# A two-layer hybrid encoder on one core: order of the feed-forward slots, place of the mixer steps, weight remainders on GpSimd, chunk states by scans

**Profiler page.** The page is one execution under the profiler, slowest core; times in us unless marked ns, Lnnn a source line. Parts: engine busy times, 40 slices in busy tenths (PEclk is TensorE's granted clock), DMA queues, the critical chain, the costliest instruction groups (busy, mean ns, idle before and its releaser), DMA issues.

```text
span 3429.1 us, 39998 instructions
## 1 busy us (share of the span) xinstructions
PE 2888.8 (84%) x16272; PEld 2398.8 (70%) x16272; DVE 1892.1 (55%) x2821; ACT 1260.2 (37%) x2014; POOL 0.2 (0%) x4
## 2 busy tenths in 40 slices
PE   7976489889886889979978788998988778789998
PEld 6865369677674668967766566986776566667776
DVE  4544434555656565535565666454566556465565
ACT  4362323344324333334433333334432333232332
POOL 0000000000000000000000000000000000000000
PEclk9985579999988899989989899999999889899999
DMA  4200022111211123211111113221111111322221
GB/s 152 86 1 1 0 68 106 68 55 44 74 50 55 44 86 111 100 56 47 65 65 53 49 56 111 100 86 50 50 62 56 56 50 57 122 74 74 92 86 68
DMA packets 70580, 230.13 MB, mean 67 GB/s; under 512 B 7678, under 2 KB 9854, under 8 KB 70398
## 3 DMA queue, kind: packets, MB, share of 16 engines
q1 hardware_dynamic: 70398, 227.58, 19.2%
HBM read 219.16 MB, written 8.39 MB: 66 GB/s over the span
## 4 chain that ended last, share of the span: by engine, by line
PE 66%; DVE 19%; ACT 9%; issue 5%; DMA 0%; SPq 0%; ACTq 0%; DVEq 0%
PE ps L439 18%; PE ps L441 17%; PE ps L440 17%; DVE wlo L1165 3%; PE ps L582 2%; PE ps L686 2%; ACT whi L799 2%; DVE accv L1246 1%; DVE accv L1248 1%; ACT accv L848 1%; PE ps L640 1%; DVE st L1396 1%; PE ps L572 1%; DVE accg L1265 1%; DVE accv L1267 1%
## 5 line engine op out<-in xcount | busy, mean ns | idle before, releaser
L439 PE MATMUL ps<-hh,wlo 128*128 128x512 f32 x1952 | 800.3, 410 | 24.3 <-DVE hl L1197 11.4
L441 PE MATMUL ps<-hh,whi 128*128 128x512 f32 x1952 | 778.4, 399 | 0.0
L440 PE MATMUL ps<-hl,whi 128*128 128x512 f32 x1952 | 777.0, 398 | 0.0
L1165 DVE TENSOR_TENSOR wlo<-raw,whi 128x1024 fp32r<-128x1024 f32 x388 | 468.5, 1223 | 495.8 <-ACT whi L799 493.2
L799 ACT ACTIVATE whi<-raw 128x1024 fp32r<-128x1024 f32 x388 | 399.8, 1050 | 153.1 <-PE ps L441 152.8
L439 PEld LDWEIGHTS ps<-hh,wlo 128*128 128x128 f32 x1952 | 377.0, 193 | 112.3 <-issue 33.8
L440 PEld LDWEIGHTS ps<-hl,whi 128*128 128x128 f32 x1952 | 376.6, 193 | 84.5 <-issue 5.0
L441 PEld LDWEIGHTS ps<-hh,whi 128*128 128x128 f32 x1952 | 375.4, 192 | 84.9
L439 PE MATMUL ps<-acth,wlo 128*128 128x512 f32 x704 | 316.8, 450 | 132.4 <-DVE x L1273 107.1
L1273 DVE TENSOR_TENSOR x<-x,ps 128x512 f32<-128x512 f32 x352 | 238.5, 686 | 297.0 <-PE ps L441 296.6
L440 PE MATMUL ps<-actl,whi 128*128 128x512 f32 x704 | 301.0, 428 | 0.0
(11 more groups left out here) (199 smaller groups left out, 3432.2 us busy)
## 6 DMA issues: line engine op xcount, KB each, us to landing
raw<-d_w_ffn SPq DMA_DIRECT2D x264, 512.0 KB, 3.2
raw<-d_w_units SPq DMA_DIRECT2D x124, 512.0 KB, 3.6
d_x_out<-x SPq DMA_DIRECT2D x32, 256.0 KB, 5.3
x<-d_x_in SPq DMA_DIRECT2D x3, 2048.0 KB, 12.3
x<-d_x_out SPq DMA_DIRECT2D x2, 2048.0 KB, 11.9
x<-d_x_in SPq DMA_DIRECT2D x8, 256.0 KB, 4.8
w2s<-d_w2p SPq DMA_DIRECT2D x4, 256.0 KB, 3.7
ropec<-d_rope SPq DMA_DIRECT2D x4, 128.0 KB, 3.2
```

The costliest lines, as they stand in the source:

```text
L439: pe.matmul(out, stat[1], mov[0], start=first, stop=False)
L440: pe.matmul(out, stat[0], mov[1], start=False, stop=False)
L441: return pe.matmul(out, stat[0], mov[0], start=False, stop=end)
L1165: dve.tensor_tensor(wlo[:, LO[m], :, :], raw[:, LO[m], :, :], whi[:, HI[m], :, :].bitcast(F32), ALU.subtract).then_inc(lo_ready, 1)
```

**Old kernel.**

| what | us |
|---|---|
| median of 3 runs | 3437.32 (3431.86 to 3443.49) |
| the profiled execution's own time | 3430.87 |
| its span, first to last instruction | 3429.1 |
| TensorE busy | 2888.8 (84%) |
| VectorE busy | 1892.1 (55%) |
| ScalarE busy | 1260.2 (37%) |
| GpSimd busy | 0.2 |

**Computes.**

```python
h = rms_norm(x, norm_mix_g)
proj = h @ w_in                          # 2864 columns: attention, GLA and mLSTM parts
attn = axial_gqa_attention(...)          # 8 heads, 2 key heads, rotary positions
gla  = gla_mixer(...)                    # gated linear attention, both directions, a state per chunk
mls  = mlstm_mixer(...)                  # mLSTM, 4 heads, both directions
x = x + concatenate([attn, gla, mls]) @ w_out
u = centred_dwconv(rms_norm(x, norm_ffn_g) @ w_up, conv_w, conv_b)   # 3 taps along the tokens
gate, val = split(u, 2)                  # 2816 columns each
x = x + (silu(gate) * val) @ w_down
```

**Patch.** The four down-projection slots of a pair no longer follow each other: of the twelve slots of a pair six up and four down slots alternate (`FF_SLOTS`). `rounded_after` says after which slot a gated tile is rounded. ScalarE makes at most one `whi` after each feed-forward slot, and only when the unit that held the buffer has been used up to then (`may_split`, `split_after`). `wlo` is made on GpSimd in the same order. `MIX_STEPS` has a share of time for each step, and `steps_beside` lays them by it over 128 slots, in the last mixed pass over 114, since there the output projection and the last normalisation are put at slot 116 of the feed-forward (`OUT_AT`) and the 16 slots after it. Inside the mixer, TensorE does the query and key transposes and the GLA key transposes one step later than the work they need; the scores of an mLSTM head alternate between two banks; VectorE's division and remainders for a head are cut into more steps. The chunk states are laid with the chunk innermost, ScalarE copies each chunk's own part out of PSUM (`gla_own`, 4 instructions per direction), GpSimd lays out the decays, and two scans per direction on VectorE make the states. The matmuls that read a state (L647 before) therefore read every sixteenth element.

```diff
+FF_SLOTS = []
+for _jj in range(FF_PAIRS + 1):
+    _u = [("up", 2 * _jj, w, h) for w in range(2) for h in range(2)]
+    _v = [("up", 2 * _jj + 1, w, h) for w in range(2) for h in range(2)]
+    _d = [("down", _jj - 1, 0, h) for h in range(SB)]
+    if _jj == 0:
+        FF_SLOTS += _u + _v
+    elif _jj == FF_PAIRS:
+        FF_SLOTS += _d
+    else:
+        FF_SLOTS += [_u[0], _u[1], _u[2], _d[0], _u[3], _d[1], _v[0], _d[2], _v[1], _d[3], _v[2], _v[3]]
...
+OUT_AT = 8 + 12 * (FF_PAIRS - 2)
...
-MIX_STEPS = [("qk", tt) for tt in range(SB + 1)]
-MIX_STEPS += [("att", i) for i in range(N_ATT + 3)]
...
-MIX_SPAN = 126
-def steps_after(slot):
...
+def may_split(m, stage):
+    return m < len(UNITS) and (HI_BEFORE[m] is None or THROUGH[HI_BEFORE[m]] <= stage)
...
+MIX_STEPS = [(("qk", tt), 3.0) for tt in range(SB + 1)]
+MIX_STEPS += [(("att", i), 1.0) for i in range(N_ATT + 3)]
...
+              (("kv", 1, 3), 0.5), (("own", 1), 1.5), (("chain", 1), 2.5)]
+MIX_STEPS += [(("tile", tt), 2.0) for tt in range(SB + 1)]
+MIX_STEPS += [(("gnorm", i), 1.5) for i in range(3)]
+MIX_STEPS += [(("rows", i), 1.5) for i in range(9)]
...
+def steps_beside(span):
+    total, at, out = sum(share for _, share in MIX_STEPS), 0.0, [[] for _ in FF_SLOTS]
+    for step, share in MIX_STEPS:
+        out[int(at / total * span)].append(step)
+        at += share
+    return out
+BESIDE = [None] + [steps_beside(len(FF_SLOTS) - 4)] * (N_PASS - 2) + [steps_beside(OUT_AT - 2)]
...
+        def rounded_after(n):
+            kind, j, which, half = FF_SLOTS[n]
+            if kind == "down" and half == SB - 1 and j < FF_PAIRS - 1:
+                return 2 * j + 2
+            if kind == "up" and j == 1 and (which, half) == (0, 1):
+                return 0
+            if kind == "up" and j % 2 == 0 and j and (which, half) == (0, 0):
+                return j - 1
+            return FT - 1 if kind == "up" and j == FT - 1 and (which, half) == (1, 1) else None
...
+            def heads_step(p, s):
                 rb, xb = R_at[p % NSEQ], X_at[p % NSEQ]
-                if tt == SB:
+                if s == 0:
                     return
+                tt = s - 1
...
+                if i == 3:
                     pe.wait_ge(ao_done, AH * (p + 1))
                     if d:
-                        pe.wait_ge(state_ready, 60 * p + 30)
+                        pe.wait_ge(own_ready, 4 * (2 * p + 1))
                     pe.wait_ge(gx_used, 8 * p + 4 * d + 2)
...
                     kt = i - 2
-                    pe.wait_ge(stk_lo, 3 * (at + w + 1))
-                    if w or kt:
-                        pe.wait_ge(wt_ready, 8 * (at + w) + 2 * kt)
+                    if kt == 0:
+                        pe.wait_ge(stk_lo, 3 * (at + w + 1))
+                        if w:
+                            pe.wait_ge(wt_ready, 8 * (at + w))
+                    elif kt == 1:
+                        pe.wait_ge(mr_ready, 2 * (at + w) + 2)
+                        pe.wait_ge(rb_used, 2 * (at + w) + 2)
+                    else:
+                        pe.wait_ge(wt_ready, 8 * (at + w) + 2 * (kt - 1))
                     k = xb["ks2"][:, w % 2, kt * P:(kt + 1) * P]
-                    pe.matmul(ps[:, 5, :], k, xb["ql2"][:, w % 2, :], start=True, stop=False)
-                    pe.matmul(ps[:, 5, :], k, xb["qh2"][:, w % 2, :], start=False, stop=True).then_inc(qk_psum, 1)
+                    pe.matmul(ps[:, 5 - kt % 2, :], k, xb["ql2"][:, w % 2, :], start=True, stop=False)
+                    pe.matmul(ps[:, 5 - kt % 2, :], k, xb["qh2"][:, w % 2, :], start=False,
...
+                        for step in BESIDE[p][n]:
                             mix_step(p, step)
-                beside = side_norm(p, "out")
-                for o in range(KT):
-                    if beside and o == 3:
-                        sum_squares(beside[0])
...
-                if half == 0:
-                    first = UNIT_AT[("up", f, j, which) if kind == "up" else ("down", f, 2 * j, 2)]
-                    split_to(first + (3 if kind == "up" else 3))
-                if kind == "up" and half == 1:
+                if kind == "up":
                     at = FT * f + j
...
-                        if j % 2 or j == 0:
-                            round_act(f, j)
-                if kind == "down" and half == 3 and j + 1 < FF_PAIRS:
-                    round_act(f, 2 * j + 2)
+                if rounded_after(n) is not None:
+                    round_act(f, rounded_after(n))
+                split_after(ff_stage(f, n))
...
-                elif i == 3:
...
+            def gla_own(p, d):
+                st = R_at[p % NSEQ]["st"][d]
+                act.wait_ge(kv_psum, SB * (2 * p + d + 1))
+                if d:
+                    act.wait_ge(gx_used, 8 * (p + 1))
+                for r in range(4):
+                    act.activation(st[:].rearrange("p a e (t r) -> p a e t r", r=4)[:, :, :, :, r],
+                                   ps[:, 4 + r, :].rearrange("p (t a e) -> p a e t", t=SB, a=2),
+                                   ACT.Copy).then_inc(own_ready, 1)
...
+            def last_norm(n):
+                s = (N_PASS - 1) % NSEQ
+                if 0 <= n < 4:
+                    square(N2_LAST, s, 2 * n)
+                    square(N2_LAST, s, 2 * n + 1)
+                elif n == 5:
+                    root(N2_LAST)
+                elif 7 <= n < 7 + KT:
+                    round_rows(N2_LAST, s, n - 7)
...
-                if half == 0:
-                    first = UNIT_AT[("up", f, j, which) if kind == "up" else ("down", f, 2 * j, 2)]
-                    split_to(first + 3)
-                if kind == "up" and half == 1:
-                    at = FT * f + j
...
-                        dve.tensor_tensor(accv[:], accg[:], accv[:], ALU.mult).then_inc(act_ready, 1)
-                        if j % 2 or j == 0:
-                            rest_of_act(f, j)
-                if kind == "down":
+                at = FT * f + j
...
                         dve.tensor_tensor(x[:, o, :], x[:, o, :], ps[:, 2 + o % 2, :], ALU.add).then_inc(d_done, 1)
-                    if half == 3 and j + 1 < FF_PAIRS:
-                        rest_of_act(f, 2 * j + 2)
+                if rounded_after(n) is not None:
+                    rest_of_act(f, rounded_after(n))
...
-            def gla_chain(p, d, part):
-                st = R_at[p % NSEQ]["st"][d]
-                at = 30 * (2 * p + d)
-                if part == 0:
-                    dve.wait_ge(kv_psum, 4 * (2 * p + d + 1))
-                    dve.wait_ge(aL_ready, 2 * p + d + 1)
...
-                    for hp in range(2):
-                        own = ps[:, 4 + c % 4, (c // 4 * 2 + hp) * HD:(c // 4 * 2 + hp + 1) * HD]
-                        if m == 0:
...
-                            dve.wait_ge(state_ready, at + 2 * m + hp - 1)
-                            before = c - 1 if d == 0 else c + 1
-                            ins = dve.scalar_tensor_tensor(st[:, hp, c, :], st[:, hp, before, :],
-                                                           aL[:, d, hp, c:c + 1], own, ALU.mult, ALU.add)
...
+            def gla_chain(p, d):
+                st, dec = R_at[p % NSEQ]["st"][d], X_at[p % NSEQ]["dec"]
+                back = slice(None, None, -1) if d else slice(None)
+                dve.wait_ge(own_ready, 4 * (2 * p + d + 1))
+                dve.wait_ge(dec_ready, 2 * p + d + 1)
+                for hp in range(2):
+                    own = st[:, hp, :, :].rearrange("p e c -> p (e c)")[:, back]
+                    ins = dve.tensor_tensor_scan(own, dec[:, hp, :, :].rearrange("p e c -> p (e c)")[:, back], own,
+                                                 0.0, ALU.mult, ALU.add)
+                ins.then_inc(state_ready, 1)
...
+        @block.gpsimd
+        def _(pool):
...
+                while split[0] <= min(n, len(UNITS) - 1):
+                    m = split[0]
+                    pool.wait_ge(hi_ready, m + 1)
+                    pool.tensor_tensor(wlo[:, LO[m], :, :], raw[:, LO[m], :, :], whi[:, HI[m], :, :].bitcast(F32),
+                                       ALU.subtract).then_inc(lo_ready, 1)
+                    split[0] += 1
...
+                dec = X_at[p % NSEQ]["dec"]
+                pool.wait_ge(aL_ready, 2 * p + d + 1)
+                if d:
+                    pool.wait_ge(state_ready, 2 * p + 1)
+                first = NCH - 1 if d else 0
+                pool.tensor_copy(dec[:], aL[:, d, :, :].unsqueeze(2).to_broadcast([P, 2, HD, NCH]))\
+                    .then_inc(dec_copied, 1)
+                pool.wait_ge(dec_copied, 2 * p + d + 1)
+                pool.memset(dec[:, :, :, first:first + 1], 0.0).then_inc(dec_ready, 1)
+            def clear_scores(p):
...
+                if step == ("prep", 0, 1):
+                    decays(p, 0)
+                elif step == ("chain", 0):
+                    decays(p, 1)
+                elif step == ("tile", 0):
```

(48 more changed lines are left out.)

373 lines of the change are left out of this document (208 added, 165 removed).

**After the run.** The edit saved 4.3% of the run time.

The changed kernel takes 3289.88 us (median of 4 runs, 3287.59 to 3296.54) against 3439.72 us (4 runs); the ratio is 0.957, with a 95% interval from 0.9548 to 0.9593. Faster was right. The time lies 170 us above the forecast of 3120 us, and 10 us above the upper end of the range.

The account below looks back on a forecast made before the run. The prediction held that TensorE, at work for 66% of the span, is fed late in some stages. Its terms summed to -313 us from the profiled 3430.9 us, giving 3118, put down as 3120 us; range 2990 to 3280 us.

Parts of the forecast that it names:

- the hindrance: Rival: VectorE and GpSimd obstruct each other where both read two SBUF operands; +130 us, 3250 us, chance 0.17.
- the places of the steps: Rival: the mixer still sets the pace, TensorE meeting VectorE's head work; (c) and (d) give half, 3224 us, chance 0.13.
- (a): Last feed-forward: alternating up and down slots removes waits for additions to x, less 0.7 us per pair; -38 us.
- (b): Down-projections in the mixed stages: 85% of 105 us idle time in front of them goes; -89 us.
- (c): Mixer steps in the mixed stages: later transposes, second score bank and shorter VectorE queue save 46 us per stage; -138 us.
- (d): TensorE's clock in the mixed stages: 64% of the loss comes back as idle time falls; -69 us.
- (e): Last normalisation: 16 slots beside it cover all TensorE waits but that for the spread; -18 us.
- (f): First mixer: second score bank gains 10 us, chunk states cost 1.7 us more per direction; -6 us.
- (g): New costs: GpSimd's queue, late second down units, strided state reads at L647, output projection; +45 us.
- GpSimd as the bound: Rival: slow low halves on GpSimd make the kernel slower, deciding at 6.0 us each; 3627 us at 7 us, chance 0.07.
- the third rival: VectorE and GpSimd obstruct each other where both read two SBUF operands; +130 us, 3250 us, chance 0.17.

Follow-up runs that it names:

- run 14: Changed kernel, low halves still on GpSimd, with VectorE's weighting in an mLSTM head put ahead of the remainders and the division; 3290.62 us.
- run 12: The kernel of run 6 with the share of an mLSTM head's step raised from 1.3 to 1.8; 3165.68 us.
- run 6: Changed kernel with low halves on VectorE, a slot for each attention step, and the weighting first in an mLSTM head; 3161.88 us.
- run 1: Changed kernel with the low halves put back on VectorE, at the places where GpSimd had them; 3242.66 us.
- run 11: Steps of run 6, but only 87 of 388 low halves on VectorE, behind the gated product, the others on GpSimd; 3149.28 us.
- run 10: The kernel of run 6 with the four down-projection slots of a pair together again; 3233.67 us.
- run 7: Changed kernel with the scores of an mLSTM head back in one PSUM bank; 3318.99 us.
- run 13: Changed kernel, low halves still on GpSimd, with a slot of its own for each attention step; 3223.23 us.
- run 2: Changed kernel with an operand of the gated product in PSUM, in the last feed-forward from its fifth tile on; 3270.28 us.

**Why the prediction failed, step by step.**

Two rivals came at once. I had weighed them as alternatives, with 130 and 104 us, and let the range end just above the worse. The losses are separate: 47 to 55 us net for the hindrance, 67 to 81 us for the places of the steps. The first came as described, but stood in the sum at nothing. The second came in its effect and not by the way it named: it spoke of VectorE's work in the mLSTM heads, and neither another order in a head (run 14) nor more room for the heads (run 12) changed the time. With neither loss (run 6) the kernel is at 3162, 42 us from the forecast. (The sum itself comes to 3124 and was put down as 3120.)

- **(a) Last feed-forward, -38 us:** -19. A pair takes 35.64 us. The path was right: I had 7.7 us from ScalarE's first step to the low half, in 8.25. The trace has 9.61 (3053.44 to 3063.05): the product's 1.8 us more. It took the margin of 0.55 us and left 1.36, and 1.40 us is the wait. The second gap of a pair, 0.64 us, is additions to x queued behind the other tile's product. In runs 1 and 11 a pair takes 33.3 to 33.4 us, as forecast. The low half itself is 2408 ns (median), as forecast.
- **(b) Downs in the mixed stages, -89:** the idle time in front of all down-projections is 87.0 us instead of the 23 that (a) and (b) leave; TensorE waits there for `actl` (the 40.2 of "issue"), for additions to x (25.1) and for low halves (21.6). Mis-sized: run 10 puts both terms at 72 us where I had 127.
- **(c) Mixer steps, -138:** about -55. TensorE's waits in mixer steps were 75 us per stage; 62 are left in each of the first two mixed stages and 44 in the third. L543 and the scores went as forecast. But the second bank is shared with the row spread (run 7), L572's wait doubled where half of it was to go (9.3 to 18.0 us in the first mixed stage), and the new places of the steps were put at no cost: "attention's 35 steps are now laid over 28 slots" stood in the text only as a reason to take half of a gain. Other places are worth 67 us (run 13). Whether the doubled attention steps make that up, or the places of the steps behind them, stays open. This is the step that failed most. What is put closer together has to be priced as a cost, with the wait of the step that follows at once.
- **(d) Clock, -69:** next to nothing. The first two mixed stages stayed at 0.90, with 20 us less idle time instead of 68, and TensorE's busy time in the first rose from 531 to 540 us. In run 11 the same stage has 573 us, 54 us idle and a clock of 0.94.
- **(e) Last normalisation, -18:** right in the waits: of 18.1 us 1.5 are left, beside 1.7 for the spread.
- **(f) First mixer, -6:** -21 (308 to 286.5 us). The scores' wait fell from 25.7 us to 6.6, and the row spread's rose by 5.9: 13 us net, where 10 were forecast. What the scans and the later transposes gave of the rest wasn't tried; the ScalarE copies, taken at 0.6 us each, last 1.1 (L1050).
- **(g) New costs, +45:** L647's counterpart L713 is busy 42.7 us instead of 32.2, with no idle time in front: 10 us, as taken. The other parts weren't taken apart.
- **GpSimd as the bound:** it didn't come; a low half takes 2.4 us, far from 6.

The rule of the Trainium skill that I set beside the third rival (SBUF — State Buffer, who interferes with whom) says that a VectorE instruction with two SBUF inputs contends with a GpSimd instruction that reads SBUF, for a lock that only one of them can hold. The trace agrees: the product ends 0.5 us after the low half, and with one operand in PSUM it takes 0.69 us (run 2). I gave this rival 0.17, because no row bore on it; the order of ScalarE's queue, shown with the change, had a `whi` between the last convolution and the rounding, and so a low half beside the product.

**What to carry to other kernels.**

Work moved from VectorE to GpSimd is not free for VectorE: list which of VectorE's instructions read two SBUF operands, see which of them GpSimd's new work will meet each time round, and keep that work off those on the path (another slot, another engine for these few, an operand in PSUM). When steps are laid closer together, look for the ones that wait for the step just before them, and measure the places stage by stage: one stage can gain where another does not. And rivals that don't exclude each other are to be added up before a range is closed.

**What the runs showed of the hardware that I had not expected.**

The stretch is large, and mostly whole: of 88 products 67 took 2.38 us or more (the median is 2486 ns), 13 lay between and 8 took 0.68, and VectorE lost 398 us of busy time to it over the kernel, yet 242 us of stretch (1735.9 us busy less 105.9 of low halves in run 11, against 1387.9) are left in the fastest kernel, which beats the one without any (run 6). GpSimd too can be the one that waits: its low half took 2340 ns at least and 4363 at most, and the four above 4.3 us lay beside scans of the chunk states on VectorE.
